# Attention stage of a fused two-block kernel: another order of the eight heads' scores, rotations and transposes

### Which function is being tuned?

```python
ATT_HEAD_DIM = 128
ATT_HEADS = D_MODEL // ATT_HEAD_DIM      # 8
ATT_KV_HEADS = 2
...
    a_q = apply_partial_rope(rms_norm_2(a_q.reshape(B, S, ATT_HEADS, ATT_HEAD_DIM), q_norm_g), cos, sin)
...
        s = jnp.einsum('bqcgd,bqncd->bqcgn', qg, k_g).astype(jnp.float32) * scale
        s = jnp.where(valid[:, :, None, None, :], s, -jnp.inf)
        p = jax.nn.softmax(s, axis=-1).astype(v_g.dtype)
        o = jnp.einsum('bqcgn,bqncd->bqcgd', p, v_g)
```

### What does the change do?

On TensorE the scores of head i+2 now come after the values of head i, and `turn` of head i+3 between the transposes and the values of head i. On ScalarE the exponentials of head i+2 follow the copies of head i. On VectorE the order per head becomes: rotation i+3, output i, normalisation i+1, maxima i+2, query scaling i+4. The row sums get a second buffer. The hardware loops over pairs of heads of TensorE and ScalarE are written out for eight heads; GpSimd keeps its loop.

```diff
-        n_max, r_sum = take(2 * TT), take(TT)
+        n_max, r_sum = take(2 * TT), take(2 * TT)
...
-            def body(j, e, ahead):
-                i = 2 * j + e
-                if ahead >= 1:
-                    pe.wait_ge(s["nm_r"], TT * i + TT)
-                    scores(i + 1, 1 - e)
+            def spread(i, e):
                 pe.wait_ge(s["pn_r"], TT * i + TT)
...
+            def values(i, e):
                 pe.wait_ge(s["att_done"], i + 1)
...
-                if ahead >= 2:
-                    turn(i + 2, e)
 
             turn(0, 0)
             scores(0, 0)
             turn(1, 1)
-            att_steps(pe, body)
+            pe.wait_ge(s["nm_r"], TT)
+            scores(1, 1)
+            turn(2, 0)
+            for i in range(ATT_H):
+                e = i % 2
+                spread(i, e)
+                if i + 3 < ATT_H:
+                    turn(i + 3, 1 - e)
+                values(i, e)
+                if i + 2 < ATT_H:
+                    pe.wait_ge(s["nm_r"], TT * (i + 2))
+                    scores(i + 2, e)
...
+            exponentials(0, 0)
+            exponentials(1, 1)
+            for i in range(ATT_H):
                 for n, k in enumerate(K_ORDER):
...
-            att_steps(act, body)
+                if i + 2 < ATT_H:
+                    exponentials(i + 2, i % 2)
...
-                if ahead >= 1:
-                    scores(i + 1, 1 - e)
-                if ahead >= 2:
-                    queries(j + 1, e)
-                output(j, e)
-                if ahead >= 2:
-                    dve_rope(dve, i + 9, aq[:, e], sa)
...
+            queries(0)
             dve_rope(dve, 7, aq[:, 0], sa)
-            queries(0, 1)
+            queries(1)
             scores(0, 0)
             dve_rope(dve, 8, aq[:, 1], sa)
+            queries(2)
+            scores(1, 1)
+            dve_rope(dve, 9, aq[:, 0], sa)
+            normal(0, 0)
+            queries(3)
             for i in range(ATT_H):
-                body(i // 2, i % 2, min(2, ATT_H - 1 - i))
+                if i + 3 < ATT_H:
+                    dve_rope(dve, i + 10, aq[:, (i + 1) % 2], sa)
+                output(i)
+                if i + 1 < ATT_H:
+                    normal(i + 1, (i + 1) % 2)
+                if i + 2 < ATT_H:
+                    scores(i + 2, i % 2)
+                if i + 4 < ATT_H:
+                    queries(i + 4)
```

More of the change, by code:

```diff
@@ L1375, in build @@
         t_at = {0: (b[3], 0), 2: (g_bank[1], 0), 3: (g_bank[0], 0), 1: (g_bank[0], P)}
[L1377 to L1383, removed]
         def pe_att(pe):
@@ L1424, in pe_att, with exponentials @@
             turn(1, 1)
-            att_steps(pe, body)
+            pe.wait_ge(s["nm_r"], TT)
[10 more added lines that the diff above has]
+                    scores(i + 2, e)
         def act_att(act):
-            def body(j, e, ahead):
-                i = 2 * j + e
+            def exponentials(i, e):
                 act.wait_ge(s["nms"], i + 1)
@@ L1433, in body @@
                     act.activation(m, m, ACT.Exp, scale=P ** -0.5, bias=n_max[:, 4 * e + q:4 * e + q + 1],
-                                   accum_out=r_sum[:, q:q + 1]).then_inc(s["ex_a"], 1)
+                                   accum_out=r_sum[:, 4 * e + q:4 * e + q + 1]).then_inc(s["ex_a"], 1)
+            exponentials(0, 0)
+            exponentials(1, 1)
+            for i in range(ATT_H):
                 for n, k in enumerate(K_ORDER):
@@ L1438, in body, with queries, output @@
                     act.copy(p_t[:, koff[k]:koff[k] + SEQ - k * P], bk[:, o:o + SEQ - k * P]).then_inc(s["pt_sb"], 1)
-            att_steps(act, body)
+                if i + 2 < ATT_H:
+                    exponentials(i + 2, i % 2)
         def dve_att(dve):
-            def queries(j, e):
-                i, h = 2 * j + e, j + HPK * e
+            def queries(i):
+                h, e = i // 2 + HPK * (i % 2), i % 2
                 dve.wait_ge(s["r_r"], h + 3)
-                dve.scalar_tensor_tensor(aq[:, e], q_all[:, bass.ds(h, 1)].rearrange("p a t -> p (a t)"),
-                                         gains[:, G_QN:G_QN + 1], q_sq[:, bass.ds(h, 1)].rearrange("p a t -> p (a t)"),
+                dve.scalar_tensor_tensor(aq[:, e], q_all[:, h], gains[:, G_QN:G_QN + 1], q_sq[:, h],
                                          ALU.mult, ALU.mult).then_inc(s["r_y"], 1)
-            def output(j, e):
-                i, h = 2 * j + e, j + HPK * e
+            def output(i):
+                h = i // 2 + HPK * (i % 2)
                 dve.wait_ge(s["pv_ps"], i + 1)
-                o = o_att[:, bass.ds(h, 1)].rearrange("p a t -> p (a t)")
-                dve.scalar_tensor_tensor(o, o, 1.0, b[4][:], ALU.add, ALU.mult).then_inc(s["att_done"], 1)
+                dve.scalar_tensor_tensor(o_att[:, h], o_att[:, h], 1.0, b[4][:], ALU.add, ALU.mult).then_inc(s["att_done"], 1)
             def scores(i, e):
@@ L1466, in scores, with normal @@
                 dve.tensor_scalar(nm, nm, -P ** -0.5, None, ALU.mult).then_inc(s["nms"], 1)
-            def body(j, e, ahead):
-                i = 2 * j + e
+            def normal(i, e):
                 dve.wait_ge(s["ex_a"], TT * i + TT)
-                dve.reciprocal(r_sum, r_sum).then_inc(s["rs_r"], 1)
+                r = r_sum[:, 4 * e:4 * e + 4]
+                dve.reciprocal(r, r).then_inc(s["rs_r"], 1)
                 dve.wait_ge(s["rs_r"], i + 1)
@@ L1474, in body @@
                     m = ms[e][:, off[q]:off[q] + P * (q + 1)]
-                    dve.tensor_scalar(m, m, r_sum[:, q:q + 1], None, ALU.mult).then_inc(s["pn_r"], 1)
-                if ahead >= 1:
-                    scores(i + 1, 1 - e)
-                if ahead >= 2:
-                    queries(j + 1, e)
-                output(j, e)
-                if ahead >= 2:
-                    dve_rope(dve, i + 9, aq[:, e], sa)
-            queries(0, 0)
+                    dve.tensor_scalar(m, m, r_sum[:, 4 * e + q:4 * e + q + 1], None, ALU.mult).then_inc(s["pn_r"], 1)
+            queries(0)
             dve_rope(dve, 7, aq[:, 0], sa)
-            queries(0, 1)
+            queries(1)
             scores(0, 0)
             dve_rope(dve, 8, aq[:, 1], sa)
-            for i in range(ATT_H):
-                body(i // 2, i % 2, min(2, ATT_H - 1 - i))
+            queries(2)
[3 more added lines that the diff above has]
+            queries(3)
+            for i in range(ATT_H):
+                if i + 3 < ATT_H:
[7 more added lines that the diff above has]
+                    queries(i + 4)
         def pool_att(pool):
```

### Where does the old version spend its time?

One profiled execution on the slowest core, in us unless ns is written; L12 is line 12 of the kernel. 1 busy time (PEld: TensorE's weight loads), 2 busy tenths in 40 slices (PEclk: granted clock), 3 DMA queues, 4 the chain that ended last, 5 costly groups with the idle time before them and its releaser, 6 DMA issues.

```text
span 1801.0 us, 24801 instructions
## 1 busy us (share of the span) xinstructions
PE 1654.7 (92%) x9418; PEld 1310.4 (73%) x9418; DVE 991.0 (55%) x1489; ACT 681.3 (38%) x1033; POOL 245.4 (14%) x220
## 2 busy tenths in 40 slices
PE   6899979999999968899779888998889899999999
PEld 3777757888888846467447776867768778888887
DVE  5455544444444464478666657476574644444443
ACT  6355543323232334224445335263353332323142
POOL 0133430000000120233100401304013000000000
PEclk8999989999999989899999999999999999999999
DMA  4222202333333332123003122121220223333333
GB/s 135 71 60 71 71 24 82 105 94 94 93 104 94 94 88 71 46 70 84 24 9 97 37 59 71 48 71 36 60 70 26 81 83 96 94 102 93 100 94 98
DMA packets 258157, 135.06 MB, mean 75 GB/s; under 512 B 10699, under 2 KB 254940, under 8 KB 258068
## 3 DMA queue, kind: packets, MB, share of 16 engines
q1 hardware_dynamic: 258068, 133.84, 26.6%
HBM read 131.64 MB, written 2.18 MB: 74 GB/s over the span
## 4 chain that ended last, share of the span: by engine, by line
PE 71%; DVE 10%; issue 9%; ACT 7%; POOL 2%; DMA 0%; DVEq 0%; POOLq 0%; PEldq 0%; ACTq 0%; SPq 0%; PEld 0%
PE bank L229 18%; PE bank L231 17%; PE bank L230 17%; PE bank L1574 3%; PE bank L491 2%; DVE arena L1872 2%; ACT w_hi L209 1%; DVE w_lo L213 1%; PE bank L493 1%; PE bank L492 1%; PE bank L1395 1%; PE bank L1416 1%; PE bank L1131 1%; PE bank L1590 1%; PE bank L1623 1%
## 5 line engine op out<-in xcount | busy, mean ns | idle before, releaser
L229 PE MATMUL bank<-h_hi,w_hi 128*128 128x512 f32 x1040 | 427.3, 411 | 60.8 <-DVEq L1891 23.0
L230 PE MATMUL bank<-h_lo,w_hi 128*128 128x512 f32 x1040 | 413.1, 397 | 0.0
L231 PE MATMUL bank<-h_hi,w_lo 128*128 128x512 f32 x1040 | 412.6, 397 | 0.0
L213 DVE TENSOR_TENSOR w_lo<-raw,w_hi 128x1024 fp32r<-128x1024 f32 x218 | 276.6, 1269 | 128.1 <-ACT w_hi L209 126.2
L209 ACT CAST w_hi<-raw 128x1024 fp32r<-128x1024 f32 x234 | 244.7, 1046 | 270.4 <-PE bank L231 262.6
L229 PEld LDWEIGHTS bank<-h_hi,w_hi 128*128 128x128 f32 x1040 | 200.4, 193 | 126.8 <-DVE w_lo L213 53.0
L229 PE MATMUL bank<-m_hi,w_hi 128*128 128x512 f32 x608 | 237.9, 391 | 6.5 <-DVE w_lo L213 6.3
L230 PE MATMUL bank<-m_lo,w_hi 128*128 128x512 f32 x608 | 236.7, 389 | 0.0
L231 PE MATMUL bank<-m_hi,w_lo 128*128 128x512 f32 x608 | 236.7, 389 | 0.0
L230 PEld LDWEIGHTS bank<-h_lo,w_hi 128*128 128x128 f32 x1040 | 200.6, 193 | 45.1 <-issue 5.1
L231 PEld LDWEIGHTS bank<-h_hi,w_lo 128*128 128x128 f32 x1040 | 200.0, 192 | 43.4
(11 more groups left out here) (273 smaller groups left out, 1999.3 us busy)
## 6 DMA issues: line engine op xcount, KB each, us to landing
raw<-in_l_w_ff SPq DMA_DIRECT2D x64, 512.0 KB, 4.0
raw<-in_w_in SPq DMA_DIRECT2D x64, 512.0 KB, 3.8
raw<-in_w_mlp_up SPq DMA_DIRECT2D x32, 512.0 KB, 3.9
raw<-in_w_mlp_down SPq DMA_DIRECT2D x32, 512.0 KB, 3.7
raw<-in_l_w_in SPq DMA_DIRECT2D x24, 512.0 KB, 3.8
raw<-in_l_w_out SPq DMA_DIRECT2D x8, 512.0 KB, 3.7
arena<-gb_rows SPq DMA_DIRECT2D x16, 256.0 KB, 4.6
raw<-in_w_out SPq DMA_DIRECT2D x8, 512.0 KB, 3.7
```

The lines of the kernel that those rows point to most:

```text
L213: dve.tensor_tensor(w_lo[q.par][:], raw[q.par][:], w_hi[q.par][:].bitcast(F32), ALU.subtract).then_inc(s["w_ready"], 1)
L229: pe.matmul(g_bank[q.par][:], w_hi[q.par][:, k], hi[:, k], start=(k == 0), stop=False)
L230: pe.matmul(g_bank[q.par][:], w_hi[q.par][:, k], lo[:, k], start=False, stop=False)
L231: last = pe.matmul(g_bank[q.par][:], w_lo[q.par][:, k], hi[:, k], start=False, stop=(k == KT - 1))
```

### How long did it take before?

| quantity | value |
|---|---|
| median of 3 runs | 1806.14 us (1801.63 to 1806.4) |
| the profiled execution | 1802.75 us, span 1801.0 us |
| attention, from the first query scaling to the next stage's first matmul | 866.1 to 942.4 us of the span |
| TensorE busy, whole span | 1654.7 us (92%) |
| TensorE / VectorE / ScalarE busy, 877 to 928 us | 40.81 / 36.07 / 22.14 of 51.00 us |
| granted TensorE clock, 866 to 877 / 877 to 928 / 928 to 942.3 us | 0.69 / 1.00 / 0.88 |

### What was predicted before the run?

Steady attention heads were taken as bound by a ring through the query scaling, 8.2 us against 8.47, gaining about 1 us over four or five heads, plus 0 to 1 us at start and end: 1804.8 us, range 1800 to 1809.

### Faster or slower?

Run time went up by 0.82%.

| | before | after |
|---|---|---|
| median | 1803.89 us (4 runs) | 1818.38 us (4 runs, 1817.69 to 1819.21) |
| ratio after / before | | 1.0082, 95% interval 1.0068 to 1.0096 |
| span of the profiled execution | 1801.0 us | 1816.3 us |
| attention stage in it | 866.1 to 942.4: 76.25 us | 868.9 to 961.3: 92.36 us |
| everything else in it | 1724.75 us | 1723.9 us |

The change made the kernel slower by 0.8%. The stage is 16.1 us longer and all other stages together are within a microsecond of what they were.

The account below looks back on a forecast made before the run.

Parts of the forecast that it names:

- TensorE's old hole: Attention, each steady head: 1.63 us in which scores wait for VectorE's rotation; rotating three heads ahead takes it away.
- Another ring, through the query scaling: Attention, steady heads: turn i+4 needs query scaling i+4, behind output i; 8.2 us a round, gaining about 0.25 us a head.
- ScalarE has slack in every head: Attention, every head: ScalarE was said to have slack; no size was given.
- Start and end of the stage: Attention's prologue, with more before its first output, and last two heads, with nothing to hide behind: together 0 to 1 us gained.
- The way to slower: Attention: longer first-normalisation wait and later holes drop TensorE's clock; up to 20 us more, about 1825 us; chance of slower 0.10.
- Writing the loops out gives nothing: Attention's hardware loops: writing them out gives nothing visible, as the chain shows no loop overhead.

### Why was the prediction wrong?

The forecast was 1804.8 us (1800 to 1809), no measurable change; measured were 1818.38 us, 0.8% slower.

**The main cause.** Heads are counted from 0. A ring is a closed path of steps, each waiting for the one before it; the ring that takes longest sets the period, the time from one head to the next. The change puts ScalarE's exponentials of head i+2 ahead of its copies of head i+1. The exponentials need row maxima that VectorE makes only after the values of head i, and the values of head i+1 need the copies. So the heads run in a ring: values, output, normalisation, maxima, exponentials, copy, values, 9.30 us a round where the old order took 8.47. With ScalarE's copies moved ahead of the exponentials and all else left as changed, the kernel took 1802.56 us, 15.8 us less than the change, and the stage 72.54 us instead of 92.36. With ScalarE's exponentials put ahead of the copies in the old kernel, its loops written out, the time rose from 1805.45 to 1832.16 us.

In what follows, values 4 are TensorE's value products of head 4, and so on.

**TensorE's old hole goes away.** The prediction took the old period of a head apart into 6.8 us of TensorE work and a hole of 1.63 us in which the scores waited for the rotation, and said that rotating three heads ahead takes that wait away. Right: in the kernel after, the scores follow the values at once, with no wait.

**Another ring, through the query scaling, sets the period at about 8.2 us.** The ring exists: TensorE waits 1.19 us a head for the query scaling. It is the longest ring only once the copies are moved ahead; then the period is 7.96 us. The sum was 0.24 us too high. With the copies ahead the kernel came out in the range of the forecast: 1802.56 us, a ratio to before of 0.9987 (0.9975 to 0.9999), with a stage of 72.54 us against 76.25.

**"ScalarE has slack in every head."** This is the step that failed: it left the ring of 9.30 us through ScalarE out of the sum, and the period was put at 8.2 us. ScalarE is indeed busy only 3.56 of 9.30 us a head after the change, as it was 3.58 of 8.47 before. But the prediction took slack of busy time for slack of order. It followed VectorE's and TensorE's new programs step by step and not ScalarE's, where ready copies stand behind exponentials that are not ready; ScalarE sat idle 5.74 us a head at those exponentials. The Trainium skill's page "TensorE: Matmul & The Clock Gate", section "Architectural detail: the array is 16× 32×32, not 1× 128×128", states that the queues of ScalarE and VectorE are strict first-in first-out. The trace agrees: in the kernel after, the transposes of head 3 ended by 912.98 us and were first copied at 915.69, right after the exponentials of head 4.

**Start and end of the stage gain 0 to 1 us.** Measured, the first values came 5.1 us later and the stretch from values 4 to the next stage grew by 7.9 us. This term was mis-sized too. The late first values are a property of the deeper order, and were still 5.0 us late with the copies moved ahead (19.72 us from the first query scaling, against 14.71); there the end paid this back, with values 4 to the next stage in 20.98 us against 27.65 before, so that start and end together gained 1.7 us. In the change it could not, since heads 5 and 6 still waited for their copies behind exponentials (3.4 us of TensorE idle ahead of the values of each), and because of the clock.

**The way to slower was a fall of TensorE's clock, about 1825 us.** This was the prediction's rival, in which a longer wait at the start and the holes after it lower the clock for much of the stage. The kernel did get slower, and the clock did fall, but not where and not first for that reason. Up to the first values it was granted 0.83 over 19.6 us, where the kernel before had 0.77 over 14.7 us. It was 1.00 through the first steady heads of the kernel after and fell only from the values of head 4 on. There the values took 4.10, 3.80, 4.62 and 3.93 us where 2.41 is the time at full clock, and the last transposes 2.40 where the kernel with the copies moved ahead took 1.31: 7.9 us in sum. The kernel before paid 1.5 us of this kind too, in its last head (transposes 2.29 and values 2.88 us), so that some 6.4 of the 16.1 us are the lower clock. It is a follow-up cost, not the cause: with the copies moved ahead, the clock stayed at 1.00 from the first values to the end of the stage.

**Writing the loops out gives nothing.** Right for the total: with that alone the kernel took 1804.57 us, a ratio of 0.9995 (0.9986 to 1.0005).

### What carries over to other kernels?

When a pipeline over heads or tiles is deepened, write down each engine's program for two rounds and follow every closed path through all of them, the lightly loaded engine first: an engine that is busy 38% of the time can set the period if ready work stands behind work that isn't. In such a queue the work that frees the bound engine soonest goes first, here the copies ahead of the exponentials of a later head. A deeper order also pays at its start, here 5 us, and earns that back only if the last rounds really run faster.

### What did the runs show of the hardware that was not expected?

The granted clock does not follow the single wait ahead of a stretch. In the kernel after, the values at 916.39 and at 925.70 had the same wait of 1.10 us ahead of them, and the round ahead of the second was like the one ahead of the first (TensorE busy 6.99 of 9.30 us in both); the first took 2.41 us at a granted clock of 1.00, the second 4.10 us, and the window from 925.7 to 929.6 shows 0.56. With ScalarE's order put into the old kernel, waits of 2.87 us were followed by full-clock values of 2.40 us in some heads and by 3.65 to 4.08 us in others. Why one and not the other stays open.

In the last heads of the kernel after, three stretches read so (window; length in us, then busy us and instructions of PE, PEld, DVE, ACT and POOL, granted TensorE clock, DMA share, GB/s). The first is the values of head 4, the second the scores and transposes behind them, the third the values of head 6:

```profile
925.70:929.60 3.90, 3.90 (x8) 2.31 (x9) 0.49 (x1) 0.66 (x3) 0.00 (x0) 0.56 0.01 2
929.60:933.30 3.70, 3.65 (x19) 2.25 (x17) 3.45 (x13) 0.00 (x0) 0.00 (x0) 1.00 0.00 0
...
947.30:952.00 4.70, 4.61 (x8) 2.28 (x8) 0.00 (x0) 0.73 (x3) 0.00 (x0) 0.50 0.00 0
```

A stretch at 0.50 runs at the lower level, 1.2 GHz, and one at 1.00 at 2.4 GHz; 0.56 is a stretch in which the level changed. The Trainium skill's page "TensorE: Matmul & The Clock Gate", section "What's actually happening", says that the throttled state is the default and activity releases it. The trace agrees in part: within the values from 925.70 to 929.79, in which TensorE was busy throughout, the clock came back, and it was 1.00 from 929.60 on; but in the window of the values of head 6, with TensorE busy 4.61 of 4.70 us, it stayed at 0.50.
